# Compression rows in four pieces between the mixer's projection tiles

**Trace summary.** One profiled execution on the slowest core, in us unless ns is written; L12 is line 12 of the kernel. 1 busy time (PEld: TensorE's weight loads), 2 busy tenths in 40 slices (PEclk: granted clock), 3 DMA queues, 4 the chain that ended last, 5 costly groups with the idle time before them and its releaser, 6 DMA issues. The chain is left out here.

```text
span 1762.1 us, 28514 instructions
## 1 busy us (share of the span) xinstructions
PE 1717.1 (97%) x10554; PEld 1487.8 (84%) x10554; DVE 1260.3 (72%) x2359; ACT 966.4 (55%) x1634; POOL 20.4 (1%) x20
## 2 busy tenths in 40 slices
PE   7999999999999999999999999999999999899998
PEld 6888899998888888888899989788878878767887
DVE  6666787567876667666876668766677896886775
ACT  5444565565554446444645565555556556563474
POOL 1000000000000000000000000000000000000000
PEclk9999999999999999999999999999999999999999
DMA  7545555634545454554556425455544544203531
GB/s 309 191 179 197 196 192 182 232 137 184 188 183 199 179 215 156 196 196 179 209 195 235 174 108 216 168 190 189 202 181 157 202 147 176 107 2 144 203 120 60
DMA packets 29906, 311.66 MB, mean 177 GB/s; under 512 B 3312, under 2 KB 3696, under 8 KB 4848
## 3 DMA queue, kind: packets, MB, share of 16 engines
q1 hardware_dynamic: 28944, 307.18, 46.7%
q0 software_dynamic: 864, 3.15, 0.5%
HBM read 309.26 MB, written 1.05 MB: 176 GB/s over the span
## 5 line engine op out<-in xcount | busy, mean ns | idle before, releaser
L492 ACT ACTIVATE region_r<-ring 128x1024 fp32r<-128x1024 f32 x505 | 525.1, 1055 | 356.1 <-PE psum L888 334.2
L498 DVE TENSOR_TENSOR ring_r<-ring,region_r 128x1024 fp32r<-128x1024 f32 x497 | 593.7, 1221 | 129.8 <-ACT region_r L492 124.8
L888 PE MATMUL psum<-xs_r,region_r 128*128 128x256 f32 (+2 forms) x3160 | 581.0, 331 | 2.7 <-ACT region_r L492 1.2
L888 PEld LDWEIGHTS psum<-xs_r,region_r 128*128 128x128 f32 (+1 forms) x3160 | 467.2, 189 | 65.2 <-issue 7.7
L888 PE MATMUL psum<-region_r 128*128 128x512 f32 (+3 forms) x1056 | 330.7, 381 | 0.0
L888 PE MATMUL psum<-xs_r,ring_r 128*128 128x256 f32 x2344 | 317.0, 278 | 0.0
L888 PEld LDWEIGHTS psum<-xs_r,ring_r 128*128 128x128 f32 x2344 | 303.5, 188 | 15.8
L888 PE MATMUL psum<-region_r,xs_r 128*128 128x512 f32 (+2 forms) x1056 | 272.2, 351 | 6.5 <-DVE region L2727 3.0
L888 PEld LDWEIGHTS psum<-region_r 128*128 128x128 f32 (+2 forms) x1056 | 193.1, 185 | 36.3 <-DVE region_r L2407 0.6
L888 PEld LDWEIGHTS psum<-region_r,xs_r 128*128 128x128 f32 x1056 | 183.4, 189 | 36.9 <-ACT xs_r L1821 4.8
L888 PE MATMUL psum<-ring_r,region_r 128*128 128x512 f32 (+1 forms) x472 | 169.4, 375 | 0.0
(11 more groups left out here) (255 smaller groups left out, 1560.0 us busy)
## 6 DMA issues: line engine op xcount, KB each, us to landing
ring<-in_weights SPq DMA_DIRECT2D x192, 1536.0 KB, 6.3
gpost<-in_posts POOLq DMA_DIRECT2D x6, 512.0 KB, 4.1
cst<-in_const SPq DMA_DIRECT2D x1, 1213.0 KB, 23.0
xs<-in_mem SPq DMA_DIRECT2D x1, 1024.0 KB, 5.8
x<-in_x SPq DMA_DIRECT2D x1, 1024.0 KB, 8.3
out<-x SPq DMA_DIRECT2D x2, 512.0 KB, 2.6
pars<-in_par SPq DMA_DIRECT2D x1, 368.0 KB, 6.3
p<-in_par SPq DMA_DIRECT2D x1, 206.0 KB, 23.0
```

Of the source, the lines that this page charges most:

```text
L492: eng.activation(unit.high, unit.raw, ACT.Copy).then_inc(h_ready, 1)
L498: eng.tensor_tensor(unit.low, unit.raw, unit.high.bitcast(F32), ALU.subtract).then_inc(l_ready, 1)
L888: ins = pe.matmul(bank, lhsT, rhs, start=start, stop=stop)
```

**Old kernel.**

- time, median of 3 runs: 1763.72 us (1763.35 to 1766.14)
- profiled execution: 1763.85 us, span 1762.1 us
- TensorE busy: 1717.1 us, 97%
- VectorE busy: 1260.3 us, 72%
- ScalarE busy: 966.4 us, 55%
- HBM traffic: 176 GB/s over the span

**Computes.**

```python
# kc, vc: projections of the normed rows, 2 groups x 64 features, 256 tokens
# blocks: windows of 16 tokens, one every 8 tokens or so, NCMP of them, plus a position term
flat_k = blocks(kc) + cmp_pos_k        # (NCMP, 16 * 64) for each group
flat_v = blocks(vc) + cmp_pos_v
hid_k = flat_k @ cmp_k_w1              # 1024 -> 256
hid_v = flat_v @ cmp_v_w1
k_cmp = gelu(hid_k + cmp_k_b1) @ cmp_k_w2
v_cmp = gelu(hid_v + cmp_v_b1) @ cmp_v_w2
p_cmp = softmax(mask(q @ k_cmp.T * scale))   # times a gate, then into the branch's sum
```

**Modification.** The eight compression units are packed as four chunks of two units (a quarter of the key weights and the same quarter of the value weights), and these chunks stand between chunks of projection tiles; `kc` and `vc` move from near the end to the second chunk. Two banks that are not in the `G` pair hold the sums of the hidden rows through the four pieces. Transposition, keys and scores follow the tiles `kslc`, `qm` 0 and `qm` 1, and the four early gate tiles come behind `tok` in one row. High parts of all units go through the six places in turn; ScalarE and VectorE make all units whose place is free by the time of the tile in hand (`roomy`), and the first three gate units after them. One of two empty chunks per layer goes, so the number of chunks stays.

```diff
+MIX_CHUNKS = [
+    [("u", 0), ("cg", 0), ("bg", 0)], [("kc", 0), ("vc", 0), ("u", 1)], [("cg", 1), ("bg", 1), ("u", 2)], [("hid", 0)],
+    [("cg", 2), ("bg", 2), ("u", 3)], [("hid", 1)], [("cg", 3), ("bg", 3), ("q", 0)], [("hid", 2)],
+    [("q", 1), ("q", 2), ("q", 3)], [("hid", 3)], [("kslc", 0), ("kwin", 0), ("qm", 0)], [("qm", 1), ("qm", 2), ("qm", 3)],
+]
-GATE_CHUNKS, EMPTY_CHUNKS, BRANCH_CHUNKS, OUT_CHUNKS = 8, 2, 4, 3
+GATE_CHUNKS, EMPTY_CHUNKS, BRANCH_CHUNKS, OUT_CHUNKS = 8, 1, 4, 3
...
+MIXER_AHEAD = MIXER_UNITS + GATE_UNITS[:3]
+
+def roomy(u):
+
+    room = [LAYER_ROOM[LAYER_SPLIT.index(v)] for v in MIXER_AHEAD]
+    return next((n for n, free_at in enumerate(room) if free_at > LAYER_USED.index(u)), len(room))
...
-    for kind, at in ROPED:
-        j.add("T", "rot", kind, at)
+    for c in range(2):
+        j.put(4 + c, "hid", c)
+    rotated = [("rot", kind, at) for kind, at in ROPED]
+    for name in (*rotated[:4], ("hidT", 0), ("hidT", 1), *rotated[4:], ("cmp_kv",), ("cmp_S", 0), ("cmp_S", 1), ("cmp_PT",)):
+        j.add("T", *name)
...
# TensorE
+                def compressed(n, first):
+
+                    units = [Split(first + c) for c in range(2)]
+                    jobs = [Job("hid", c) for c in range(2)]
+                    if n == 0:
+                        pe.wait_ge(flat_ready, 2 * lay[0] + 2)
+                        for job in jobs:
+                            job.wait_empty(pe)
+                    for c, (job, unit) in enumerate(zip(jobs, units)):
+                        for part, w, ready in ((0, unit.high, h_ready), (1, unit.low, l_ready)):
+                            pe.wait_ge(ready, unit.count)
+                            for j in range(4):
+                                ends = part == 1 and n == j == 3
+                                mm(job.bank[PAIRED, 0:256], flat_parts[:, c, 4 * n + j].rearrange("p h n -> p (h n)"),
+                                   w[:, j * 256:(j + 1) * 256], n == part == j == 0, ends, job.full if ends else None)
+                        used.append(h_room)
+                    used.append(w_used[first // 3 % SLOTS])
...
+                def hidden_turned():
+
+                    jobs = [Job("hidT", c) for c in range(2)]
+                    for c, job in enumerate(jobs):
+                        Job("hid", c).wait_emptied(pe)
+                        job.wait_empty(pe)
...
+                for (kind, at), u in MIX_STEPS.items():
+                    if kind == "hid":
+                        compressed(at, u)
+                        continue
+                    split_feature(Job(kind, at), u)
+                    if u % 3 == 2:
+                        used.append(w_used[u // 3 % SLOTS])
                     rotated()
                     if (kind, at) in ROPED:
                         turn_next.append((kind, at))
+                    if kind == "kslc":
+                        hidden_turned()
+                    elif (kind, at) == ("qm", 0):
+                        compressed_keys()
+                    elif (kind, at) == ("qm", 1):
+                        compressed_scores()
...
-                hidden_turned(0)
-                gate_tile(0)
-                hidden_turned(1)
...
-                gate_tile(1)
-                job.wait_emptied(pe)
...
-                gate_tile(2)
-                gate_tile(3)
+                for n in range(EARLY_GATES):
+                    gate_tile(n)
...
# VectorE
+                def lows_by(u):
+                    for v in MIXER_AHEAD[made[0]:roomy(u)]:
+                        low_part(dve, v)
+                    made[0] = max(made[0], roomy(u))
```

More of the change, by code:

```diff
@@ L69 @@
 MTILE = KD * P
-FFN_CHUNKS, A_CHUNKS, B_CHUNKS, C_CHUNKS, D_CHUNKS = FT, 8, 1, 2, 3
-GATE_CHUNKS, EMPTY_CHUNKS, BRANCH_CHUNKS, OUT_CHUNKS = 8, 2, 4, 3
+MIX_CHUNKS = [
[3 rows of a table added]
+]
+FFN_CHUNKS, A_CHUNKS, B_CHUNKS, C_CHUNKS = FT, len(MIX_CHUNKS), 1, 2
+GATE_CHUNKS, EMPTY_CHUNKS, BRANCH_CHUNKS, OUT_CHUNKS = 8, 1, 4, 3
 AT_KEYS = 0
@@ L78 @@
 AT_B = AT_A + A_CHUNKS
-AT_D = AT_B + B_CHUNKS
-AT_GATE = AT_D + D_CHUNKS
+AT_GATE = AT_B + B_CHUNKS
 AT_EMPTY = AT_GATE + GATE_CHUNKS
@@ L105 @@
 N_BRANCH = 12
-N_FFN, N_A, N_B, N_GATE, N_OB, N_OA = 3 * FT, 24, 3, 24, 24, 8
+N_FFN, N_B, N_GATE, N_OB, N_OA = 3 * FT, 3, 24, 24, 8
 EARLY_GATES = 4
-AB_UNITS = [*range(U_A, U_A + N_A), *range(U_B, U_B + N_B)]
-CMP_UNITS = [*range(3 * AT_D, 3 * AT_D + 8)]
-CMP_PLACES = [("gate", 0), ("gate", 1), ("gate", 2), ("cmp", 0)] + [("ring", n) for n in range(4)]
+MIX_STEPS = {name: U_A + 3 * c + n for c, names in enumerate(MIX_CHUNKS) for n, name in enumerate(names)}
+B_UNITS = [*range(U_B, U_B + N_B)]
+MIXER_UNITS = [u + part for (kind, _), u in MIX_STEPS.items() for part in range(2 if kind == "hid" else 1)] + B_UNITS
 GATE_UNITS = [*range(U_GATE, U_GATE + N_GATE)]
@@ L116 @@
 MEMORY_UNITS = [*range(3 * AT_C, 3 * AT_C + 5)]
-LAYER_SPLIT = [*range(U_FFN1, U_FFN1 + N_FFN), *MEMORY_UNITS, *AB_UNITS, *CMP_UNITS, *GATE_UNITS, *BRANCH_UNITS, *OUT_UNITS,
+LAYER_SPLIT = [*range(U_FFN1, U_FFN1 + N_FFN), *MEMORY_UNITS, *MIXER_UNITS, *GATE_UNITS, *BRANCH_UNITS, *OUT_UNITS,
                *range(U_FFN2, U_FFN2 + N_FFN)]
@@ L154, in place @@
 def place(u):
-    if u in CMP_UNITS:
-        return CMP_PLACES[u - CMP_UNITS[0]]
     for kind, first, n in (("gate", U_GATE, N_GATE), ("branch", U_BRANCH, N_BRANCH)):
@@ L174, in held_before @@
     kind, at = place(u)
-    if u in CMP_UNITS:
-        return U_FFN1 + N_FFN - 1
+    if kind == "gate" and at < 3:
+        return MEMORY_UNITS[-1]
     if kind == "out":
@@ L204 @@
 TAIL_ROOM = occupants(TAIL_SPLIT, TAIL_SPLIT, LAYER_USED)
+MIXER_AHEAD = MIXER_UNITS + GATE_UNITS[:3]
+def roomy(u):
+    room = [LAYER_ROOM[LAYER_SPLIT.index(v)] for v in MIXER_AHEAD]
+    return next((n for n, free_at in enumerate(room) if free_at > LAYER_USED.index(u)), len(room))
 BANKS = {"G": 2, "T": 2, "Y": 4}
 FIRST_BANK = {"G": 0, "T": 2, "Y": 4}
[L210 to L214, removed]
+MIX_TILES = [name for name in MIX_STEPS if name[0] != "hid"]
 ROPED = [("q", a) for a in range(4)] + [("kslc", 0), ("kwin", 0)]
@@ L304, in layer_jobs @@
         j.add("G", kind, at)
-    for kind, at in ROPED:
-        j.add("T", "rot", kind, at)
+    for c in range(2):
[3 more added lines that the diff above has]
+        j.add("T", *name)
     for i in range(NT):
         j.add("Y", "tok", i)
-    for c in range(2):
-        j.add("G", "hid", c)
     for n in range(EARLY_GATES):
         j.add("G", "gate", *divmod(n, 3))
-    for name in (("hidT", 0), ("hidT", 1), ("cmp_kv",), ("cmp_S", 0), ("cmp_S", 1), ("cmp_PT",)):
-        j.add("T", *name)
     j.attention("mix", MIX_UNITS)
@@ L475, in __init__ @@
                 kind, at = place(u)
-                self.high = {"ring": highs, "cmp": cmp_highs, "gate": gate_highs, "branch": branch_highs, "out": out_highs,
+                self.high = {"ring": highs, "gate": gate_highs, "branch": branch_highs, "out": out_highs,
                              "even_out": even_highs, "odd_out": odd_highs, "held": held_highs}[kind][at]
@@ L654, in build @@
                       region_r[:, at_q:at_q + UNIT]]
-        cmp_highs = [gpost_r[:, 0, :]]
+        PAIRED = slice(0, 4 * NCMP)
         flat_parts = region_r[:, at_y + CF * SEQ:at_y + CF * SEQ + 2 * 16 * 4 * NCMP]\
@@ L873, in body @@
                     pool.wait_ge(x_ready, 2 + 6 * lay[0] + (2 if j == 2 else 0))
-                    if j == 2:
-                        Job("hid", 0).wait_emptied(pool)
                     pool.dma_start(gpost[:, slot, :], posts[3 * lay[0] + j].partition_broadcast(P))\
@@ new lines, in hidden_turned @@
+                def hidden_turned():
[3 more added lines that the diff above has]
+                        job.wait_empty(pe)
+                    for m in range(2):
+                        for c, job in enumerate(jobs):
+                            mm(job.bank[:, m * P:m * P + 2 * NCMP], usb[PAIRED, c, m * P:(m + 1) * P], C("pair")[PAIRED, :],
+                               True, True, job.full if m else None)
@@ new lines, in compressed_keys @@
+                def compressed_keys():
+                    job = Job("cmp_kv")
+                    job.wait_empty(pe)
+                    Job("hidT", 0).wait_emptied(pe)
+                    for g in range(2):
+                        for m in range(2):
+                            mm(job.bank[g * HD:(g + 1) * HD, 0:NCMP], A("w2k")[:, m * HD:(m + 1) * HD],
+                               hk[:, m, g * NCMP:(g + 1) * NCMP], m == 0, m == 1)
+                    Job("hidT", 1).wait_emptied(pe)
+                    for g in range(2):
+                        for m in range(2):
+                            mm(job.bank[:, (g + 1) * HD:(g + 2) * HD], hv[:, m, g].rearrange("p j n -> p (j n)"),
+                               A("w2v")[:, m * HD:(m + 1) * HD], m == 0, m == 1, job.full if g and m else None)
@@ new lines, in compressed_scores @@
+                def compressed_scores():
```

(178 more changed lines are left out.)

**Estimate beforehand.** TensorE was taken to bound the mixer, so only its gaps and slow stretches could be won. 1763.7 - 6.0 (old chain's gaps and slow clock) + 2.0 (shared-bank wait) = 1759.7 us, range 1755.5 to 1764.5.

**Outcome.** Run time stayed within half a per cent, up by 0.31%.

| | before | after |
|---|---|---|
| time, median of 9 runs | 1763.72 us (1761.42 to 1766.89) | 1769.80 us (1766.87 to 1771.82) |
| ratio to before, 95% interval | | 1.0031 (1.0022 to 1.0040) |
| span of the profiled execution | 1762.1 us | 1770.0 us |
| TensorE busy | 1717.1 us | 1722.0 us |
| VectorE busy | 1260.3 us | 1257.2 us |

A forecast was written before the change was run, and what follows sets the result against it.

The forecast's parts named there:

- the term of the sum for this very wait: Transpositions after the last rotation, sharing its bank: TensorE waits for VectorE's read, 1 us per layer, 2 us in all.
- the gaps of the old chain: Both layers' mixers, hidden rows to scores: idle time and lowered clock cost 6.0 us together, most of it expected back.
- 1.5 and 1.7 us to a lowered clock: Old order: 1.50 us more for sixteen projection matmuls behind the first layer's chain, 1.7 us more in the second layer.
- One detail of the old order: Old dependent chain (hidden rows, transposition, gelu, keys, scores): claimed one gate tile between steps.
- The way to slower that was named: Pieces wait for VectorE's subtraction (2.44 us against TensorE's 1.9): 4.4 us in both layers, about 1767.3 us; slower's chance 0.13.
- the estimate was 311: Compression weights asked for over a longer stretch: about 311 GB/s, two chunks of 1536 KB in 10.1 us, under 403 seen.
- The wait on the key rows' scatter: Mixer: the wait of 0.49 us on VectorE's scatter of the key rows moves and stays.

**Why the prediction was wrong.**

**The main cause.** The new order puts the transposition of the hidden rows right behind a rotation and into the same bank, and VectorE's list has four subtractions, 4.63 us together and none of them wanted yet, ahead of its read of that bank. TensorE stands for 3.58 us in each of the two layers, and the matmuls behind that run at a lowered granted clock: the transposition and the tile after it took 6.87 and 6.24 us in the two layers, where they take 3.86 us in the kernel without the wait. The cost is 7.2 + 5.4 = 12.6 us. When the transposed rows were given other banks and nothing else was changed, the kernel took 1757.6 us in place of 1769.8, 12.2 us less, and both the wait and the slow tile were gone. When the bank stayed shared but VectorE read it ahead of the four subtractions, the wait was 0.61 us and the kernel took 1758.5 us.

**The step that failed** is the term of the sum for this very wait. The sum was the old time of 1763.7 us, less 6.0 us for the gaps of the old chain, plus the new wait, and gave 1759.7 us with a range up to 1764.5. The prediction saw that the transposition follows the rotation and shares its bank (one of its two halves does), and put 1 us per layer on it, 2 us in all, as an estimate from waits of that kind. The wait measured 3.58 us, and with the slow clock it cost 6.6 and 6.0 us in the two layers. What lies between is VectorE's order: the read is cheap (0.41 us), but its place in the list is behind whatever the loop makes first for that tile. With the read moved ahead the wait was 0.61 us, so an estimate of 1 us would have done for that order. The price of a bank is the time until its reader gets to it. That time can be worked out from the listing: the new loop makes all low parts whose room is free, and behind the last piece and ScalarE's copies of the hidden rows that is four at once. And the prediction priced the wait as idle time only. It did not ask what the clock would do behind it, although it had itself charged 1.5 and 1.7 us to a lowered clock behind much shorter gaps in the old order. With that wait as measured, the sum 1763.7 - 6.0 + 12.6 is 1770.3 us, against 1769.8 measured.

**What was right.** Some 6.0 us were expected from the gaps and the slow clock of the old chain. In the new order the waits of that chain are gone (0.4 and 0.3 us in each layer and 1.2 us more in the second), no slow tile follows its small matmuls, and the kernel with the new wait taken away is 1763.8 - 1757.6 = 6.2 us faster than the one before. So the idea of the change pays what it was expected to pay, and one bank takes back twice that. One detail of the old order was told wrongly: not every step of the chain had a gate tile behind it. The second transposition and the compressed keys followed each other directly, and the gaps of 0.4 and 0.3 us stood there.

**The way to slower that was named** was another one: that VectorE could not make the low parts of two compression units (2.44 us) while TensorE uses them (1.9 us). TensorE waited for no low part there in either layer, neither in the changed kernel nor in the ones with the wait removed or shortened, one of which lets VectorE stand idle for 3.84 us near the last piece. Low parts are made ahead: those of the first layer's last piece were done at 282.1 us, and TensorE came to the first of them at 289.0 us. Nor did a chunk of weights come late enough for TensorE to wait: the stretch of the pieces, 256 to 290.5 us, drew 280 GB/s where the estimate was 311.

**The wait on the key rows' scatter** was to move and stay at 0.49 us; it moved and is 0.3 us.

**What to carry to other kernels.**

When a new result goes into a bank that another engine must empty first, look up where the read stands in that engine's own list and count all that stands ahead of it, not the length of the read alone; here it was work made in advance. A read that frees something for the engine that sets the end belongs ahead of work that has slack, or the result goes into a bank that is empty already. And a wait of the engine that sets the end costs more than its length if its clock falls with it: here 5.4 us on top of 7.2.

The Trainium skill, "PSUM — Partial Sum Buffer", section "Summary: rules for kernel authors", advises a different bank, or at least a different quadrant, when PSUM is read while a matmul runs, and semaphores by bank. All kernels here guard the banks by semaphores; what a different bank is worth in time the runs show: the wait went from 3.58 us to none.

**What the runs showed of the hardware.**

The fall of the clock at the new wait was not in the prediction. After 3.58 us of idle time and the transposition, sixteen projection matmuls took 3.78 us (second layer 3.67 us) where they take about 2.1 us, and the mean granted clock over the 12 us around them was 0.72; in the first layer the eight matmuls after them were slow as well (1.91 us), in the second they were back at 1.08 us. The same wait cost 3.0 us more in the first layer and 2.4 us in the second, and the clock by stretch tells why. These are the wait and the matmuls behind it, first and second layer, in the changed kernel (length; busy us of TensorE, its weight loads, VectorE, ScalarE and GpSimd; clock; DMA share; GB/s):

```profile
293.80:297.40 3.60, 0.03 (x1) 0.01 (x1) 3.50 (x6) 2.53 (x4) 0.00 (x0) 1.00 0.99 418
297.40:304.30 6.90, 6.88 (x33) 6.84 (x34) 1.96 (x3) 2.29 (x7) 0.00 (x0) 0.52 0.12 50
944.20:947.80 3.60, 0.03 (x1) 0.02 (x1) 3.50 (x6) 2.53 (x4) 0.00 (x0) 0.78 1.02 434
947.80:954.10 6.30, 6.29 (x33) 6.24 (x34) 1.96 (x3) 2.29 (x7) 0.00 (x0) 0.59 0.13 51
```

In the first layer the clock stayed full through the wait and was at half, the lower of its two levels, for nearly all of the matmuls behind it. In the second it fell within the wait, so part of the slow time passed while TensorE stood anyway, and it was back sooner. After an idle time of 0.61 us at the same place the same sixteen took 2.16 us and the clock stayed at 1.00. In the kernel before, two gaps of 0.40 and 0.29 us among the small matmuls of the chain were followed by a slow tile all the same (3.55 us), while in its second layer a single gap of 1.24 us was followed by the sixteen at full clock:

```profile
962.72 2.07 PE L888 MATMUL psum<-xs_r,region_r 128*128 128x256 f32 x16 [1.24 <-ACT region_r L492]
```

So the length of one gap alone does not settle it; why the clock fell behind the two short gaps, and not behind the single ones of 0.61 and 1.24 us, was not separated by these runs.

The Trainium skill, "TensorE: Matmul & The Clock Gate", section "Part 1: The HAM clock gate", says that the engine has two clock levels, 1.2 and 2.4 GHz, that the lower is the default, and that activity releases the higher. The granted clock of about one half behind the wait, the sixteen matmuls in 3.78 us in place of about 2.1, and the absence of both without the wait agree with that.
